# Building the diagonal convolution weights of a decoder step on the chip instead of loading them from DRAM

## The chip, the cores and the metric

The kernel runs on 8 NeuronCores of one Trainium2 chip. Every core runs the same program on its own slice of the batch (one prompt sequence of 2048 tokens and 16 sample sequences of 4 tokens), and all read the same weights. The metric is the device time of the slowest core in microseconds (us). Each core has five engines with an instruction stream of their own: PE (matrix multiply, with its weight loads shown as PEld), DVE (VectorE), ACT (ScalarE), POOL (GpSimd) and SP (which here only issues DMAs). They meet through semaphores.

## The reference, cut to what matters

One layer: retention (branch A), a Conformer convolution module (branch B) and a cross-attention into a memory (branch C), gated, merged and projected, then a feed-forward net. The change touches the depthwise convolution of branch B alone, 31 taps over 1024 channels:

```python
def _conformer_conv(glu_in, conv_buf, conv_w, conv_b, ln_g, ln_b, w_conv_out):
    a, gt = jnp.split(glu_in, 2, axis=-1)
    u = a * jax.nn.sigmoid(gt)
    ext = jnp.concatenate([conv_buf.astype(u.dtype), u], axis=1)
    y = lax.conv_general_dilated(ext, conv_w[:, None, :].astype(u.dtype), (1,), 'VALID',
                                 dimension_numbers=('NWC', 'WIO', 'NWC'),
                                 feature_group_count=D_CONV) + conv_b
    ...
```

## The kernel before

Each core works through the prompt in four tiles of 512 tokens (`prompt_tile`, ti = 0 to 3) and then through its 64 sample rows (`sample_pass`). A tile goes through these stages, in this order in the program of every engine: A_qk (queries and keys, rotated by DVE and POOL), A_vg (values, the swish gate and the gate of branch A: six weight blocks, `tm_block`), A_ret (retention in four chunks of 128 tokens), B_conv (GLU and convolution), B_ln and C_xa (cross-attention, normalization), B_out, merge_out, the feed-forward net.

**Weights.** A weight block is a 1024x512 piece of a matrix. `WStream.get` (L434) gives it one of four buffers (`wbuf`). The first time a block is used, POOL issues a DMA that reads 2 MB of f32 from DRAM and casts it to 1 MB of bf16 on its way (L445); SP then stores the bf16 copy to a scratch tensor in DRAM (L451, `scr_w`). In the later tiles and in the sample pass, SP loads that copy (L442). So only tile 0 pays for the f32 reads. A load is placed two blocks ahead of its use in the program (`look` = 2); it has to wait until PE has used the buffer's block of four before and until that block's store has landed. The blocks are numbered here by their scratch tensors: 4 to 9 are those of A_vg, 10 and 11 the GLU blocks of channel chunks 0 to 3, 12 and 13 those of chunks 4 to 7, 14 and 15 the first two of C_xa.

**The convolution.** For each of 8 chunks of 128 channels, PE accumulates 31 matmuls, one for each tap: the stationary operand is a 128x128 diagonal matrix that holds the tap's 128 weights, the moving operand the shifted input `uT`. The host writes all these diagonals out as `dgw`, 8 x 128 x 31 x 128 f32. A second `WStream`, `DG`, with two buffers (`dgbuf`, 31x128 bf16 in each partition) and `look` = 1, brings them in as it does the weights: in tile 0 from DRAM by POOL with a cast (2 MB read for each chunk), with a store to `scr_dg` by SP; afterwards from `scr_dg` by SP. The load of chunk cc waits until PE has done the matmuls of chunk cc - 2, which used the same buffer.

The stage is written so that PE does the GLU of the next chunk ahead of the convolution of this one:

```python
        glu_stage(0)
        for cc in range(8):
            if cc + 1 < 8:
                glu_stage(cc + 1)
            conv_stage(cc)
```

**What sets the order.** Every engine runs its instructions in program order, and so does every queue of DMA issues: a DMA that waits holds back whatever its engine issues after it. A dependency is a semaphore wait that `Sched.analyze` derives from named tokens. An instruction of DVE also waits for an earlier one of DVE itself, if that is at most three instructions back and wrote the same token (L140).

## Time and profile before

| | |
|---|---|
| time, median of 2 runs | 2458.73 us (2449.78 and 2467.68) |
| the profiled execution, time | 2465.28 us |
| its span on the slowest core, core 5 | 2463.7 us (all cores: 2431.6 to 2463.7) |
| PE busy | 1884.1 us, 76% |
| DVE busy | 693.8 us, 28% |
| ACT busy | 755.1 us, 31% |
| POOL busy | 351.8 us, 14% |
| DMA queue q1 (issued by SP), share of 16 engines | 37.4%, 321.99 MB |
| DMA queue q0 (issued by POOL), share of 16 engines | 20.6%, 83.53 MB |

The span is what one core's trace covers from its first to its last instruction. All rows below are of core 5. A busy share is a mean over stages that are bound by different things, so the stages of tile 0, the only ones that the change touches, are read one by one in time: in this execution A_vg lies at about 136 to 203 us, A_ret at 203 to 252 us and B_conv at 252 to 375 us. The MB of a queue count the bytes written, so a load that casts f32 to bf16 reads twice as much as it counts.

### The profile page before, as it was taken

The numbers are of one execution on the slowest core, as the hardware profiler recorded it, in microseconds if no ns is written. First come the engines' busy times: TensorE is split into PE (matmuls) and PEld (weight loads), VectorE is DVE, ScalarE is ACT, GpSimd is POOL, SyncE is SP. The second block draws the span as 40 slices with busy tenths as digits, with TensorE's granted clock in tenths as the row PEclk, the third lists the DMA queues.
The fourth block names the chain that finished last, engine by engine and source line by source line (L and its number), as shares of the span: only waits on it lengthen the run. The fifth ranks groups of instructions, "written<-read, shape, count | busy, mean of one in ns | idle before, by whom it ended". The sixth has DMA issues, their size and how long they took to land.

```text
span 2463.7 us, 29879 instructions; the slowest of 8 cores (2431.6 to 2463.7 us)
## 1 busy us (share of the span) xinstructions
PE 1884.1 (76%) x9605; PEld 930.4 (38%) x9605; DVE 693.8 (28%) x1447; ACT 755.1 (31%) x1254; POOL 351.8 (14%) x377
## 2 busy tenths in 40 slices
PE   4475977877886988999599899959988954436565
PEld 2233333433343434444344344433434422224343
DVE  1214103320423033333502332450143223333202
ACT  1114114321143153323414432251243113434222
POOL 2142003100330021006001200510030001000120
PEclk9688999898997999999799999979999975555667
DMA  9599799999630242554024245412532458779766
GB/s 169 138 185 195 151 188 221 202 195 217 211 137 34 101 154 103 176 191 167 22 101 152 106 143 184 175 69 101 191 134 103 154 179 263 245 265 310 247 229 244
DMA packets 132292, 415.81 MB, mean 169 GB/s; under 512 B 9006, under 2 KB 79022, under 8 KB 105900
## 3 DMA queue, kind: packets, MB, share of 16 engines
q1 hardware_dynamic: 66732, 321.99, 37.4%
q0 software_dynamic: 63104, 83.53, 20.6%
q10 hardware_dynamic: 2304, 8.39, 1.0%
q8 instruction: 81, 1.33, 0.2%
q14 instruction: 71, 0.58, 0.1%
HBM read 389.40 MB, written 80.73 MB: 191 GB/s over the span
## 4 chain that ended last, share of the span: by engine, by line
PE 57%; DMA 21%; ACT 7%; DVE 7%; issue 5%; POOL 1%; DVEq 0%; SPq 0%; ACTq 0%; POOLq 0%
PE ps L421 55%; ACT arena L406 6%; DMA arena<-ck 3%; DMA arena<-w_dn 3%; DMA arena<-sret 3%; DVE arena L412 2%; DVE arena L409 2%; DMA arena<-scr_w 2%; DMA arena<-w_in 2%; PE ps L424 2%; DMA srs<-arena 1%; DMA arena<-w_up 1%; DMA arena<-xp 1%; DMA arena<-dgw 1%; DVE arena L684 1%
## 5 line engine op out<-in xcount | busy, mean ns | idle before, releaser
L421 PE MATMUL ps<-arena 128*128 128x512 bf16 (+8 forms) x8756 | 1796.4, 368 | 413.7 <-ACT arena L406 148.7
L421 PEld LDWEIGHTS ps<-arena 128*128 128x128 bf16 (+2 forms) x8756 | 849.0, 108 | 1345.0 <-issue 630.2
L406 ACT ACTIVATE arena<-arena 128x1 f32<-128x1 f32 (+11 forms) x548 | 366.8, 688 | 651.9 <-DVE arena L409 135.0
L409 DVE TENSOR_TENSOR arena<-ps,arena 128x512 f32<-128x512 f32 (+5 forms) x438 | 245.4, 589 | 971.8 <-ACT arena L406 589.5
L406 ACT ACTIVATE arena<-ps 128x512 f32<-128x512 f32 (+4 forms) x464 | 253.1, 557 | 732.2 <-PE ps L421 711.0
L409 POOL TENSOR_TENSOR arena<-arena 128x512 f32<-128x512 f32 (+5 forms) x242 | 258.7, 1082 | 863.6 <-DVE arena L827 444.6
L412 DVE SCALAR_TENSOR_TENSOR arena<-ps,arena 128x256 f32<-128x256 f32 (+3 forms) x301 | 160.8, 546 | 278.4 <-ACT arena L406 257.2
L424 PE MATMUL ps<-arena 128*128 128x128 bf16 (+3 forms) x848 | 107.2, 282 | 142.6 <-ACT arena L406 136.7
L424 PEld LDWEIGHTS ps<-arena 128*128 128x128 bf16 (+3 forms) x848 | 85.7, 136 | 164.6 <-issue 160.8
L406 ACT ACTIVATE arena<-ps,arena 128x256 bf16<-128x256 bf16 (+3 forms) x108 | 54.9, 523 | 247.2 <-PE ps L421 244.3
L412 DVE SCALAR_TENSOR_TENSOR arena<-arena,ps 128x512 f32<-128x512 f32 x128 | 86.0, 686 | 99.5 <-PE ps L421 93.9
L406 ACT ACT_TABLE_LOAD x56 | 71.8, 1283 | 53.6 <-DVE arena L416 26.6
L946 POOL DMA_DIRECT2D yp<-arena x16 | 8.8, 548 | 522.7 <-DVE arena L418 510.3
L418 DVE TENSOR_SCALAR arena<-arena 128x1 f32<-128x1 f32 (+1 forms) x53 | 7.9, 149 | 132.7 <-ACT arena L406 132.6
L409 DVE TENSOR_TENSOR arena<-arena,ps 128x512 f32<-128x512 f32 x64 | 43.7, 683 | 3.3
L1086 POOL DMA_DIRECT2D srs<-arena x16 | 14.2, 890 | 128.0 <-DVE arena L1066 107.0
L1146 DVE CAST arena<-arena 128x1024 bf16<-128x1024 f32 x16 | 11.2, 697 | 66.1 <-DMA arena<-cv 57.7
L684 DVE BATCH_NORM_STATS2 arena<-ps 128x6 f32<-128x256 f32 x64 | 27.5, 430 | 5.0
L412 DVE SCALAR_TENSOR_TENSOR arena<-arena 128x1024 f32<-128x1024 f32 (+2 forms) x18 | 22.1, 1225 | 14.7 <-ACT arena L406 14.7
L445 POOL DMA_DIRECT2D arena<-dgw x8 | 7.0, 875 | 120.2 <-PE ps L421 107.0
L827 DVE RECIPROCAL arena<-ps 128x1 f32<-128x1 f32 x64 | 10.3, 161 | 47.6 <-PE ps L421 47.6
L1159 DVE COPY arena<-ps 128x1024 bf16<-128x1024 bf16 x32 | 21.2, 664 | 3.0 <-PE ps L424 1.4
(49 smaller groups left out, 157.2 us busy)
## 6 DMA issues: line engine op xcount, KB each, us to landing
arena<-scr_w SPq DMA_DIRECT2D x164, 1024.0 KB, 5.8
scr_w<-arena SPq DMA_DIRECT2D x40, 1024.0 KB, 10.1
arena<-scr_dg SPq DMA_DIRECT2D x32, 992.0 KB, 5.4
arena<-w_in POOLq DMA_DIRECT2D x20, 1024.0 KB, 21.1
arena<-sret SPq DMA_DIRECT2D x16, 1024.0 KB, 9.4
srs<-arena POOLq DMA_DIRECT2D x16, 1024.0 KB, 7.1
arena<-ck SPq DMA_DIRECT2D x32, 512.0 KB, 5.4
arena<-cv SPq DMA_DIRECT2D x32, 512.0 KB, 5.8
```

The lines of the kernel that those rows point to most:

```text
L406: S.op("act", lambda e: e.activation(out, in_, func, **kw), r, w)
L409: S.op(eng, lambda e: e.tensor_tensor(out, a, b, op), r, w)
L412: S.op("dve", lambda e: e.scalar_tensor_tensor(out, in0, scalar, in1, op0, op1), r, w)
L418: S.op(eng, lambda e: e.tensor_scalar(out, in0, s1, s2, op0, op1), r, w)
L421: S.op("pe", lambda e: e.matmul(out, lhsT, rhs, start=start, stop=stop), r, w)
L424: S.op("pe", lambda e: e.transpose(out, in_, ident), r, w)
L684: S.op("dve", lambda e, h=h, bo=bo: e.bn_stats(stt[:, h, :], PS[bo][:, (h % 2) * HD:(h % 2 + 1) * HD]), [("ps", bo)], ["stt"])
L827: S.op("dve", lambda e, rden=rden, bo=bo: e.reciprocal(rden, PS[bo][:, HD:HD + 1]), [("ps", bo)], [("s_rden", hh)])
L946: S.dma("pool", lambda e, yo=yo, c=c: e.dma_start(out=yp[t0 + c * 128:t0 + (c + 1) * 128, :], in_=yo), r=[("xs", c % 2)], w=[("o_yp", ti, c)])
L1086: S.dma("pool", lambda e, s=s, p3=p3: e.dma_start(out=srs[s].rearrange("h (e p) v -> p (h e) v", p=128), in_=S32s[p3]), r=[("S32s", p3)], ...
L1146: S.op("dve", lambda e, par=par: e.tensor_copy(vaugs[par][:, 0, :, 0:HD], vst[0].rearrange("p (h d) -> p h d", h=NH)), [("vst", 0)], [("va ...
L1159: S.op("dve", lambda e, bt=bt, par=par, nch=nch: e.tensor_copy(kTs_[par][:, :, nch * 128:(nch + 1) * 128], PSB[bt].rearrange("p (a b) -> p ...
```

## The change

The host no longer writes the diagonals. It hands over the bare taps, arranged by channel (`cwcol`, 128 x 248 f32, 124 KB), which SP loads with the other constants; every engine's first instruction waits for these. In tile 0, among the blocks of A_vg, `build_diag(cc)` writes the 31 diagonals of one chunk into `dgbuf[cc % 2]`: 31 DVE instructions, each the 128x128 bf16 identity times a column of taps, one f32 scalar for each partition. SP then stores the buffer to `scr_dg`. All eight chunks are built and stored in A_vg, two after the two value blocks, four after the two swish gate blocks and two after the two blocks of the branch gate; since each buffer serves four chunks, the build of chunk cc waits for the store of chunk cc - 2. In B_conv of tile 0 the diagonals are then loaded from `scr_dg` by SP, as they were in the later tiles before. The tiles 1 to 3 and the sample pass load what they loaded.

```diff
-    dgw = din("dgw", [8, 128, CW, 128])
+    cwcol = din("cwcol", [128, 8 * CW])
...
+    cwt = A.tile([8, CW], F32)
...
+    S.dma("sp", lambda e: e.dma_start(out=cwt, in_=cwcol.rearrange("p (a b) -> p a b", a=8)), w=["c_cw"])
...
+    def build_diag(cc):
+        dst = dgbuf[cc % 2]
+        tok = ("dg", cc % 2)
+        for jt in range(CW):
+            TS("dve", dst[:, jt, :], ident_b, cwt[:, cc, jt:jt + 1], None, ALU.mult, None, [], [tok])
+        sap = nc.dram_tensor("scr_dg_%d" % cc, [128, CW, 128], BF16, kind="Internal").ap()
+        DG.scr[("dg", cc)] = sap
+        S.dma("sp", lambda e: e.dma_start(out=sap, in_=dst), r=[tok], w=[("scr", "dg", ("dg", cc))])
...
             tm_block(w_in, 0, 2048 + j * 512, vcons)
+            if ti == 0:
+                build_diag(j)
...
             tm_block(w_in, 0, 3072 + j * 512, gcons)
+            if ti == 0:
+                build_diag(2 + 2 * j)
+                build_diag(3 + 2 * j)
...
             tm_block(w_in, 0, 7168 + j * 512, g0cons)
+            if ti == 0:
+                build_diag(6 + j)
...
-            ds_ = DG.get(dgw[cc], ('dg', cc))
+            ds_ = DG.get(None, ('dg', cc))
```

On DVE, at the end of A_qk and the start of A_ret of tile 0, before the change (`ps` is a PSUM bank, `arena` the SBUF; the L409 rows of 128x512 are the last of the rotation, those of 128x128 the masked scores of A_ret's first chunk, one for each head):

```order
L409 TENSOR_TENSOR arena<-ps3,arena 128x512 [waits sem_pool]
L409 TENSOR_TENSOR arena<-ps2,arena 128x512
L409 TENSOR_TENSOR arena<-ps0,arena 128x128 [waits sem_pe,sem_act]
L409 TENSOR_TENSOR arena<-ps1,arena 128x128 [waits sem_pe,sem_act]
L409 TENSOR_TENSOR arena<-ps2,arena 128x128 [waits sem_pe,sem_act]
```

The same place after the change, where TENSOR_SCALAR is one tap's diagonal and `ring_sp` a store of SP (the lines between the third build and the last are left out):

```order
L411 TENSOR_TENSOR arena<-ps2,arena 128x512
L418 TENSOR_SCALAR arena<-arena 128x128
L418 TENSOR_SCALAR arena<-arena 128x128 [waits sem_dve] x30
L418 TENSOR_SCALAR arena<-arena 128x128 [waits ring_sp_0]
...
L418 TENSOR_SCALAR arena<-arena 128x128 [waits ring_sp_7]
L411 TENSOR_TENSOR arena<-ps0,arena 128x128 [waits sem_pe,sem_act]
```

The 248 diagonals stand between the rotation and the first scores of A_ret, and 30 of each 31 wait for the one before them.

On SP, the stores of A_vg's blocks and what follows them in tile 0, before the change (`ring_pool` is the landing of a load that POOL issued):

```order
L451 DMA scr_w_7<-arena 128x4096 [waits ring_sp_1,ring_pool_5]
L451 DMA scr_w_8<-arena 128x4096 [waits ring_sp_2,ring_pool_6]
L451 DMA scr_w_9<-arena 128x4096 [waits ring_sp_3,ring_pool_7]
L451 DMA scr_w_10<-arena 128x4096 [waits ring_sp_4,ring_pool_0]
L451 DMA scr_w_11<-arena 128x4096 [waits ring_sp_5,ring_pool_1]
L451 DMA scr_dg_0<-arena 128x3968 [waits ring_sp_6,ring_pool_4]
```

The same place after the change, from block 7 on (the stores of chunks 0 to 3 stand above it in the same manner), down to the first load of B_conv:

```order
L453 DMA scr_w_7<-arena 128x4096 [waits ring_sp_6,ring_pool_5]
L471 DMA scr_dg_4<-arena 128x3968 [waits ring_sp_7,sem_dve]
L471 DMA scr_dg_5<-arena 128x3968 [waits ring_sp_0,sem_dve]
L453 DMA scr_w_8<-arena 128x4096 [waits ring_sp_1,ring_pool_6]
L471 DMA scr_dg_6<-arena 128x3968 [waits ring_sp_2,sem_dve]
L453 DMA scr_w_9<-arena 128x4096 [waits ring_sp_3,ring_pool_7]
L471 DMA scr_dg_7<-arena 128x3968 [waits ring_sp_4,sem_dve]
L453 DMA scr_w_10<-arena 128x4096 [waits ring_sp_5,ring_pool_0]
L453 DMA scr_w_11<-arena 128x4096 [waits ring_sp_6,ring_pool_1]
L444 DMA arena<-scr_dg_0 128x3968 [waits ring_sp_7,ring_sp_0,ring_sp_2]
```

The stores of the diagonals moved up between those of the weight blocks, each behind a wait for DVE, and the first loads of `scr_dg` follow the store of block 11.

## Rows read from the trace of the kernel before

**Rows 1.** The page, 40 slices of the span: share of DMA busy, tenths.
```profile
DMA  9599799999630242554024245412532458779766
```

**Rows 2.** Sums over three stretches of tile 0: A_vg, A_ret, B_conv.
```profile
core 5: us, PE busy (x) PEld busy (x) DVE busy (x) ACT busy (x) POOL busy (x), PEclk, DMA share, GB/s
136.80:203.90 67.10, 50.77 (x208) 21.18 (x208) 0.00 (x0) 17.08 (x28) 25.64 (x24) 0.87 1.09 195
203.90:252.60 48.70, 23.82 (x155) 15.01 (x153) 32.25 (x91) 25.99 (x56) 4.50 (x5) 0.79 0.95 184
252.60:375.20 122.60, 104.68 (x436) 44.67 (x435) 8.24 (x14) 24.59 (x40) 8.73 (x10) 0.96 0.89 174
```

**Rows 3.** Chain of work, 280 to 330 us: start, length, what.
```profile
289.28 28.07 DMA arena<-dgw
```

**Rows 4.** Waits of PE in B_conv: us in total, times, longest.
```profile
PE ps L421 <- DMA arena<-dgw: 9.4, 1, 9.4
```

**Rows 5.** Timeline of PE in B_conv: start, length, instruction, [idle before <-releaser].
```profile
302.71 5.41 PE L421 MATMUL ps<-arena 128*128 128x512 f32 x20 [0.93 <-ACT arena L406]
317.49 8.53 PE L421 MATMUL ps<-arena 128*128 128x512 bf16 x31 [9.37 <-DMA arena<-dgw]
326.94 12.11 PE L421 MATMUL ps<-arena 128*128 128x512 f32 x51 [0.93 <-ACT arena L406]
339.99 12.11 PE L421 MATMUL ps<-arena 128*128 128x512 f32 x51 [0.93 <-ACT arena L406]
```

**Rows 6.** Timeline of DVE from A_qk to A_ret.
```profile
134.89 1.89 DVE L409 TENSOR_TENSOR arena<-ps,arena 128x512 f32<-128x512 f32 x3 [0.97 <-PE ps L421]
203.91 0.29 DVE L409 TENSOR_TENSOR arena<-ps,arena 128x128 bf16<-128x128 f32 x1 [67.12 <-ACT arena L406]
```

**Rows 7.** DVE instructions by form: busy us, mean ns of one | idle before.
```profile
L409 DVE TENSOR_TENSOR arena<-ps,arena 128x512 f32<-128x512 f32 x226 | 145.8, 687 | 322.3 <-PE ps L421 277.7 <-ACT arena L406 44.5
L412 DVE SCALAR_TENSOR_TENSOR arena<-ps,arena 128x256 f32<-128x256 f32 x128 | 58.5, 483 | 38.6 <-ACT arena L406 28.0 <-DVE arena L827 9.9
L409 DVE TENSOR_TENSOR arena<-ps,arena 128x256 bf16<-128x256 f32 x4 | 1.7, 425 | 7.4 <-PE ps L424 7.2
L418 DVE TENSOR_SCALAR arena<-arena 128x1 f32<-128x1 f32 x50 | 7.4, 149 | 120.9 <-ACT arena L406 120.9
L416 DVE TENSOR_SCALAR arena<-arena 128x64 f32<-128x64 f32 x1 | 0.2, 195 | 0.1
L416 DVE TENSOR_SCALAR arena<-arena 128x512 f32<-128x512 f32 x4 | 1.7, 427 | 0.4
```

**Rows 8.** Timeline of DVE in A_ret: two instructions, the second waiting for the first.
```profile
214.79 0.18 DVE L686 BATCH_NORM_AGGREGATE arena<-arena 128x2 f32<-128x6 f32 x1
215.07 0.43 DVE L684 BATCH_NORM_STATS2 arena<-ps 128x6 f32<-128x256 f32 x1
```

**Rows 9.** Timeline of PE: the last block of A_vg.
```profile
193.93 8.75 PE L421 MATMUL ps<-arena 128*128 128x512 bf16 x32 [4.03 <-DMA arena<-w_in]
```

**Rows 10.** The page: SP's queue, and the stores of weight blocks (us to landing).
```profile
q1 hardware_dynamic: 66732, 321.99, 37.4%
...
scr_w<-arena SPq DMA_DIRECT2D x40, 1024.0 KB, 10.1
```

**Rows 11.** DMA of `scr_dg`, stores and loads together.
```profile
DMA to landing us min/median/max: 4.1/5.5/13.7
```

**Rows 12.** Timeline of POOL in A_vg: the last load in it, and the next two.
```profile
192.06 0.92 POOL L445 DMA_DIRECT2D arena<-w_in  x1
...
204.85 1.84 POOL L445 DMA_DIRECT2D arena<-w_in  x2
```

**Rows 13.** POOL instructions by form.
```profile
L409 POOL TENSOR_TENSOR arena<-arena 128x512 f32<-128x512 f32 x96 | 120.8, 1265 | 179.3 <-DVE arena L409 89.7 <-ACT arena L406 88.1 <-POOL arena L409 0.9
```

**Rows 14.** Timelines of POOL and of DVE in the key and value projection of the memory.
```profile
57.22 0.90 POOL L445 DMA_DIRECT2D arena<-w_in  x1
```
```profile
57.97 0.43 DVE L557 CAST arena<-arena 128x512 bf16<-128x512 f32 x1 [1.35 <-ACT arena L406]
```

More of the change, by code:

```diff
@@ L346, in build @@
     S.op("dve", lambda e: e.memset(ones_f, 1.0), w=["c_ones"])
-    CONST = ["c_identf", "c_identb", "c_cv", "c_rowb", "c_mask", "c_masks", "c_css", "c_ones", "c_sel"]
+    CONST = ["c_identf", "c_identb", "c_cv", "c_cw", "c_rowb", "c_mask", "c_masks", "c_css", "c_ones", "c_sel"]
     NSLOT = 4
@@ L1262, in sample_pass @@
                     tp[:, 0:NS].rearrange("p (a b) -> p a b", a=SB), ALU.mult), [("ps", ba), tt], [("ext", cc)])
-                ds_ = DG.get(dgw[cc], ('dg', cc))
+                ds_ = DG.get(None, ('dg', cc))
                 by = bank()
@@ L1417, in host_consts @@
     cw = np.asarray(inp["conv_w"][0], f32)
-    dgw = np.zeros((8, 128, CW, 128), f32)
-    ar = np.arange(128)
-    for cc in range(8):
-        dgw[cc, ar, :, ar] = cw[:, cc * 128:(cc + 1) * 128].T
-    c["dgw"] = dgw
+    c["cwcol"] = np.ascontiguousarray(cw.reshape(CW, 8, 128).transpose(2, 1, 0).reshape(128, 8 * CW))
     return c
```

## The prediction

> **What bounds the kernel now.** I read first where DMA is busy. The slices of 61.6 us show it at nine tenths for much of the first 600 us, tile 0, and lower later [rows 1]: only there are weights read as f32. The change touches nothing outside tile 0, so the rest of the argument stays there. The sums by stage [rows 2] say what each bound is. In A_vg (136.8 to 203.9 us) the DMA share is 1.09: DMA is full, PE computes 50.8 of 67.1 us, and DVE does nothing at all. In A_ret it is DVE and ACT that take turns (32 and 26 of 48.7 us). In B_conv PE computes 104.7 of 122.6 us.
>
> Then the wait that the change removes. The chain of work goes through one load of dgw for 28.07 us [rows 3], which looks like the prize. It isn't: the chain counts the load from its issue, and PE had other work for most of that time. PE's waits in B_conv hold a single entry for dgw, 9.4 us, once [rows 4], and in PE's timeline it stands before the matmuls at 317.49 us, chunk 4 [rows 5]. The other seven chunks are in time.
>
> **What it gives back.** PE's rhythm is one chunk in 339.99 - 326.94 = 13.05 us (GLU of the next chunk, convolution, statistics). The chunk with the wait takes 326.94 - 302.71 = 24.23 us [rows 5]: 9.4 us of waiting and about 1.7 us more for 31 matmuls that take 8.53 us just behind it. So the gain is 24.23 - 13.05 = 11.2 us, if the reload from scratch is in time. That load is issued when PE has finished chunk 2, at 289.3 us [rows 3], and wanted when PE is through at 302.71 + 5.41 = 308.1 us [rows 5]: 18.8 us of cover against landings of `scr_dg` of 5.5 us in the middle and 13.7 at most [rows 11]. The wait is gone, then; if a landing took over 18.8 us, it would come back by the excess. In the queue of SP this load stands behind the stores of blocks 12 and 13, whose data has landed long before.
>
> **What the builds cost.** 248 DVE instructions stand between the rotation, whose last row ends at 134.89 + 1.89 = 136.8 us, and A_ret's first score at 203.91 us: a hole of 67.12 us [rows 6]. What fits in it is free; what does not delays A_ret, since these scores are needed by PE for its next matmuls, and PE, ACT and DVE then take turns. So the question is the time from one build instruction to the next, and the hole allows 67.1 / 248 = 0.271 us.
>
> The trace has no TENSOR_SCALAR of this shape, and I make its price of three parts. (1) Fixed time and elements: 64 f32 elements take 195 ns and 512 take 427, so (427 - 195) / 448 = 0.52 ns for an element, and 195 - 33 = 162 ns fixed [rows 7]. Against it, TENSOR_TENSOR takes (687 - 425) / 256 = 1.02 ns for an element: this form runs at double rate in f32. For 128 bf16 elements I take half of 0.52 ns again, 33 ns; bounds are 66 ns (the f32 row as it is) and 131 ns (the TENSOR_TENSOR row). (2) The scalar: in these rows it is a constant of the instruction, in the change it is a column in SBUF. The nearest pair is SCALAR_TENSOR_TENSOR of 256 elements with such a column, 483 ns, against TENSOR_TENSOR, 425 ns: 58 ns more [rows 7]. The lower bound is nothing. (3) Each waits for the one before it, which wrote the same token. Such a pair in A_ret leaves 215.07 - 214.79 - 0.18 = 0.10 us between end and start [rows 8].
>
> The sum is 162 + 33 + 58 + 100 = 353 ns, 10.9 us for a chunk and 87.5 us for all: DVE is free at 136.8 + 87.5 = 224.3 us, 20.4 us after it is wanted. Bounds: 149 + 100 = 249 ns (the row of one element, nothing for the rest: 61.8 us, inside the hole) and 162 + 131 + 58 + 100 = 451 ns (111.8 us, 44.7 us late).
>
> The Trainium skill has a shorter price: "VectorE: DVE Perf Modes", on the TRN2 errata, gives 58 + FD/Accel cycles at 0.96 GHz for SBUF to SBUF. That would be 94 ns here, an estimate of mine from that table, and with the 100 ns between two the builds would take 48 us and vanish in the hole. The row of a single element, 149 ns, is already longer [rows 7], so the trace disagrees and the row decides; the same page reports a longer fixed part as measured.
>
> **Stores and queues.** A chunk's build waits for the store of the chunk two before. A 1 MB store in tile 0 takes 10.1 us to land [rows 10], and the build of the chunk between takes 10.9 us: hidden, just. If the builds were faster, the store would set the pace instead.
>
> The eight stores, 0.97 MB each, move from B_conv into A_vg, where DMA is full. SP's queue moves 321.99 MB in 37.4% of 2463.7 us, 2.9 us of all engines for 1 MB [rows 10]. Those of chunks 0 to 3, built by 147.7, 158.6, 169.5 and 180.4 us at 10.9 us each, come ahead of A_vg's last weight block, so that block lands about 4 x 2.9 / 1.09 = 10.7 us later, and PE, which ends A_vg at 193.93 + 8.75 = 202.7 us [rows 9], ends it at 213.4 us. That lies under the builds, which end at 224.3 us. Without this cover it would cost its 10.7 us itself.
>
> Behind a store that waits for DVE, SP holds the stores of weight blocks, and POOL's loads of four blocks later wait for these. The worst is the store of block 9 behind that of chunk 6, which is built at 136.8 + 7 x 10.9 = 213 us: it lands at 223 us, and the load of block 13, issued at about 205.8 us before [rows 12], goes out then. PE wants it for chunk 4's GLU, at about 289 us plus the shift, so 60 us cover it. POOL has nothing else to issue meanwhile, since the loads of dgw are gone. The first reloads follow at about 225 us and are wanted after A_ret, 50 us later. The 124 KB of `cwcol` at the start are 0.4 us of DMA.
>
> **Sum.** +20.4 + 0.4 - 11.2 = +9.6 us. After B_conv each load of a weight block waits for PE to free a buffer, so the shift passes on unchanged to the end. The profiled execution took 2465.28 us and would take 2474.9; it lies 6.6 us above the median of the two runs, 2458.73 us. From the median the forecast is 2468 us.
>
> **The rivals.**
> - *The queue sets A_vg's end, not DVE.* If the scalar column costs nothing, an instruction takes 295 ns in all, 73.2 us, and DVE is done at 210 us; then A_vg's late block (213.4) and the store in the ring of two decide, 10.7 us late. Net 10.7 + 0.4 - 11.2: 2459 us. For it: TENSOR_SCALAR with a column does not occur before. Against: 58 ns in a pair of forms with 128 and 4 instances.
> - *DVE and POOL block each other.* POOL does 16 TENSOR_TENSOR in A_vg (four for each of the four gate blocks), 1.265 us each [rows 13]. If DVE stands still in each, less the 0.1 us it waits anyway, that is 16 x 1.165 = 18.6 us more: DVE is free at 243 us, and the total is 2468 + 18.6 = 2487 us. In the trace a CAST of DVE at 57.97 us lies beside an issue of a weight load by POOL at 57.22 us, and neither is longer than its like (0.43, 0.90) [rows 14]; none lies beside a TENSOR_TENSOR of POOL. "SBUF — State Buffer", section "Who interferes with whom", in the Trainium skill states that tensor_scalar in its two-port modes and GpSimd exclude each other for a whole instruction, whoever starts first; this trace neither shows nor excludes it for POOL's arithmetic.
> - *One element at a time.* At 451 ns the delay is 44.7 us and the time 2458.7 + 44.7 + 0.4 - 11.2 = 2493 us. This is the way to slower: the builds break even at (67.1 + 10.8) / 248 = 0.314 us from one to the next, and the kernel is 2% (49 us) slower from (67.1 + 10.8 + 49.2) / 248 = 0.512 us. For it: no 16-bit row of this form; against: the f32 rows run at double rate.
> - *All of it fits.* At 0.249 us and with stores that take nothing from the loads, only the gain is left: 2448 us. Against it stands the full DMA of A_vg.
>
> A change that doesn't do what it says is part of these: the diagonals still go through DRAM, and only the f32 read is saved, which PE felt once.
>
> **How the numbers follow.** Chances: the forecast 0.42, the queue 0.18, the blocking 0.2, one element at a time 0.1, all fits 0.06, worse than any 0.04. The likeliest gives 2468 us; its own range, with f32's 66 ns in place of 33 (+8.2 us) and the runs' scatter of 9 us to either side, is 2459 to 2485. The range that holds the cases but the last reaches from 2448 to 2493 us. Over 2%, about what a measurement of this kernel can tell from no change, means 49 us: nothing in the profile gives that much back (11.2 us is all that PE waits for), so faster has 0.01; slower needs 0.512 us for each build or two of the rivals together, 0.04; within 2% is 0.95.
>
> **What would show it.** In the new profile: no wait of PE for `scr_dg` in B_conv of tile 0 and 13.05 us between its chunks; TENSOR_SCALAR of about 0.25 us, 0.35 us from start to start, longer beside POOL's TENSOR_TENSOR if these block each other; DVE's first score at about 224 us where it was 203.9; PE's last block of A_vg before that; B_conv's end about 9 us later than at 375 us. I am wrong if DVE is done before A_vg's last block, if builds wait visibly for stores, or if a weight load in A_ret or B_conv becomes the new wait.

## The result, and the profile after

The changed kernel takes 2496.12 us (median of 11 executions) against 2460.77 us of the kernel before on the same chip: 1.0145 times as long, with a 95% interval of 1.0115 to 1.0175. That is 36 us slower. In some executions of any kernel here the cores of one die, or of both, show a lower granted clock and take longer; the ratios leave these out, and the means of the others are 2493.4 and 2457.8 us. The change stays under 2%, to which I had given 0.95, but lies 3 us above my range (2448 to 2493), and the shift is +36 us where I had forecast +9.6. The profiled execution took 2492.26 us, its span is 2490.7 us on core 4, and all rows below are of that core unless another is named.

The sums over the three stretches of tile 0 (A_vg up to the last build, A_ret, B_conv) answer to [rows 2]; columns as there.

```profile
core 4: us, PE busy (x) PEld busy (x) DVE busy (x) ACT busy (x) POOL busy (x), PEclk, DMA share, GB/s
141.90:251.10 109.20, 48.18 (x204) 20.59 (x208) 82.05 (x249) 18.36 (x30) 27.56 (x25) 0.75 0.95 202
251.10:297.00 45.90, 20.94 (x133) 14.24 (x135) 29.63 (x82) 22.52 (x47) 0.88 (x1) 0.65 0.55 137
297.00:413.00 116.00, 107.15 (x446) 46.51 (x454) 11.07 (x23) 26.71 (x45) 3.50 (x4) 0.99 0.62 153
```

The first stretch has grown from 67.1 to 109.2 us and now holds 82 us of DVE, where there was none. PE does about the same work in it as before, and DMA, at 0.95, has less to do for the time. The last stretch is shorter.

The waits of PE, first from the rotation to A_ret, then from the end of A_ret, where the 7.5 us lie, to the end of B_conv (us in total, times, longest), answer to [rows 4]:

```profile
PE ps L423 <- DVE arena L411: 42.1, 1, 42.1
PE ps L423 <- DMA arena<-w_in: 20.9, 6, 7.8
...
PE ps L423 <- DVE arena L414: 7.5, 1, 7.5
PE ps L423 <- ACT arena L408: 7.4, 8, 0.9
PE ps L423 <- DVE arena L411: 0.9, 1, 0.9
```

No wait for a diagonal is left in B_conv. One wait of 42.1 us for DVE is new, ahead of the first matmul of A_ret that needs the scores. PE's timeline in B_conv has the even rhythm of [rows 5], 13.04 us for a chunk, also where the wait for `dgw` stood:

```profile
338.60 12.11 PE L423 MATMUL ps<-arena 128*128 128x512 f32 x50 [0.93 <-ACT arena L408]
351.64 12.11 PE L423 MATMUL ps<-arena 128*128 128x512 f32 x50 [0.93 <-ACT arena L408]
364.68 12.11 PE L423 MATMUL ps<-arena 128*128 128x512 f32 x50 [0.93 <-ACT arena L408]
```

DVE's timeline shows what fills the hole of [rows 6]: the end of the rotation, the first builds, the last ones, and A_ret's first scores right behind them.

```profile
140.05 1.89 DVE L411 TENSOR_TENSOR arena<-ps,arena 128x512 f32<-128x512 f32 x3 [0.97 <-PE ps L423]
141.86 3.26 DVE L418 TENSOR_SCALAR arena<-arena 128x128 bf16<-128x128 bf16 x5
...
248.76 2.43 DVE L418 TENSOR_SCALAR arena<-arena 128x128 bf16<-128x128 bf16 x7
251.11 0.88 DVE L411 TENSOR_TENSOR arena<-ps,arena 128x128 bf16<-128x128 f32 x4
```

From the first build to the first score are 109.2 us, 0.440 us for each of 248, where I had 0.353. The instructions by form say why, in the whole stretch and then from 217 to 248 us, where POOL computes nothing (busy us, mean ns of one | idle before):

```profile
L418 DVE TENSOR_SCALAR arena<-arena 128x128 bf16<-128x128 bf16 x248 | 82.2, 333 | 27.1 <-DVE arena L418 1.6 <-DMA scr_dg<-arena 0.2
...
L418 DVE TENSOR_SCALAR arena<-arena 128x128 bf16<-128x128 bf16 x86 | 22.0, 258 | 9.3 <-DVE arena L418 0.5
```

There a build takes 258 ns and leaves 9.3 / 86 = 0.108 us to the next, about as priced. The mean of all is 333 ns. The rest is in single rows: two builds, and the POOL instructions beside them.

```profile
187.70 1.28 DVE L418 TENSOR_SCALAR arena<-arena 128x128 bf16<-128x128 bf16 x1
...
210.86 5.47 DVE L418 TENSOR_SCALAR arena<-arena 128x128 bf16<-128x128 bf16 x1
```

```profile
187.67 1.25 POOL L411 TENSOR_TENSOR arena<-arena 128x512 f32<-128x512 f32 x1 [6.40 <-ACT arena L408]
...
210.41 0.92 POOL L447 DMA_DIRECT2D arena<-w_in  x1 [7.66 <-ACT arena L408]
211.35 4.91 POOL L411 TENSOR_TENSOR arena<-arena 128x512 f32<-128x512 f32 x4
```

The first build begins 0.03 us behind a product of POOL and ends 0.06 us behind it. The second begins during an issue of a weight load and ends at 216.33 us, when four products of POOL in a row are through at 216.26. These builds stand still while POOL computes, the second one through four products in a row. Counted over the eight cores, 19 of the 248 builds lie beside a TENSOR_TENSOR of POOL and take 1184 ns in the mean, which is 17.5 us more than alone; 11 lie beside DMA issues of POOL alone and take 435 ns, 2.0 us more.

**Where the time went.** Means over the eight cores of the two profiled executions: the rotation ends 1.9 us later, the hole on DVE grows from 65.0 to 109.0 us (+44.0), the stretch from A_ret's first statistics to the first reciprocal of C_xa falls from 161.5 to 151.3 us (-10.2), all the rest together differs by -2.1, and the end moves from 2447.9 to 2481.5 us (+33.6).

### The profile page after: what moved, and what is told of

Read it like the earlier page. It is cut to its first block, busy times and chain, and to the rows that moved or that the text cites. A ratio compares the mean times of both kernels' runs of the same rounds, so it can differ in the third digit from the quotient of the medians.

```text
span 2490.7 us, 30235 instructions; the slowest of 8 cores (2467.0 to 2490.7 us)
## 1 busy us (share of the span) xinstructions
PE 1877.5 (75%) x9466; PEld 934.9 (38%) x9605; DVE 775.9 (31%) x1695; ACT 753.7 (30%) x1254; POOL 345.0 (14%) x369
## 4 chain that ended last, share of the span: by engine, by line
PE 56%; DMA 20%; DVE 9%; ACT 7%; issue 6%; DVEq 1%; POOL 0%; SPq 0%; ACTq 0%; POOLq 0%
PE ps L423 55%; ACT arena L408 6%; DVE arena L418 3%; DMA arena<-w_dn 3%; DMA arena<-w_up 2%; DMA arena<-sret 2%; DMA arena<-scr_w 2%; DVE arena L414 2%; DVE arena L411 2%; DMA arena<-cv 2%; PE ps L426 1%; DMA srs<-arena 1%; DMA scr_w<-arena 1%; DMA arena<-xp 1%; DMA arena<-ck 1%
## 5 line engine op out<-in xcount | busy, mean ns | idle before, releaser
L423 PE MATMUL ps<-arena 128*128 128x512 bf16 (+9 forms) x8617 | 1788.7, 368 | 445.5 <-ACT arena L408 141.6
L418 DVE TENSOR_SCALAR arena<-arena 128x128 bf16<-128x128 bf16 (+1 forms) x270 | 87.0, 324 | 29.8 <-DVE arena L418 1.6
L408 ACT ACT_TABLE_LOAD x56 | 71.8, 1283 | 62.8 <-DVE arena L418 37.2
L447 POOL DMA_DIRECT2D arena<-w_in x20 | 17.9, 897 | 180.9 <-PE ps L423 127.9
L1164 DVE CAST arena<-arena 128x1024 bf16<-128x1024 f32 x16 | 11.2, 697 | 65.7 <-DMA arena<-cv 60.7
L845 DVE RECIPROCAL arena<-ps 128x1 f32<-128x1 f32 x64 | 10.3, 160 | 47.2 <-PE ps L423 47.2
(48 smaller groups left out, 155.5 us busy)
## 6 DMA issues: line engine op xcount, KB each, us to landing
scr_w<-arena SPq DMA_DIRECT2D x40, 1024.0 KB, 10.3
arena<-w_in POOLq DMA_DIRECT2D x20, 1024.0 KB, 18.6
```

What stands on the lines that cost most here:

```text
L408: S.op("act", lambda e: e.activation(out, in_, func, **kw), r, w)
L418: S.op(eng, lambda e: e.tensor_scalar(out, in0, s1, None, op0), r, w)
L423: S.op("pe", lambda e: e.matmul(out, lhsT, rhs, start=start, stop=stop), r, w)
L447: op = S.make_dma("pool", lambda e: e.dma_start(out=dst, in_=src, max_dma_last_dim=2048), w=[(self.tok, slot)])
L845: S.op("dve", lambda e, rden=rden, bo=bo: e.reciprocal(rden, PS[bo][:, HD:HD + 1]), [("ps", bo)], [("s_rden", hh)])
L1164: S.op("dve", lambda e, par=par: e.tensor_copy(vaugs[par][:, 0, :, 0:HD], vst[0].rearrange("p (h d) -> p h d", h=NH)), [("vst", 0)], [("va ...
```

## The experiments

All start from the changed kernel, and each ratio is to the kernel before, timed on the same chip. From "The first two chunks early" on, a diff shows the step from the version that its paragraph builds on. Two theories were to be told apart. **DVE sets A_ret's start**: the builds, drawn out by POOL, are what PE waits for. **The stores set it**: eight stores of 1 MB ahead of A_vg's last weight blocks in a DMA that is full. "Hole" is the time on DVE from the last rotation product to A_ret's first score, and "B_conv" the time from A_ret's first statistics to C_xa's first reciprocal, both as means over the cores of the profiled execution, in us:

| kernel | hole (least to most) | B_conv | ratio, 95% interval |
|---|---|---|---|
| before | 65.0 (63.2 to 67.2) | 161.5 | |
| the change | 109.0 (108.3 to 109.9) | 151.3 | 1.0145, 1.0115 to 1.0175 |
| no wait between builds | 86.7 (79.4 to 94.0) | 155.5 | 1.0126, 1.0066 to 1.0185 |
| half of POOL's products | 100.8 (100.0 to 101.8) | 150.2 | 1.0113, 1.0059 to 1.0168 |
| one tap built, all stored | 86.1 (80.2 to 92.2) | 150.5 | 1.0124, 1.0072 to 1.0176 |
| one instruction a chunk | 87.0 (81.5 to 90.4) | 155.1 | 1.0062, 1.0024 to 1.0100 |
| all built, one tap stored | 108.9 (108.2 to 110.0) | 150.9 | 1.0136, 1.0106 to 1.0166 |
| one tap built, one stored | 65.7 (62.8 to 67.7) | 150.7 | 0.9980, 0.9959 to 1.0002 |
| built in B_conv, one instruction | 65.0 (60.6 to 67.4) | 155.3 | 0.9971, 0.9954 to 0.9988 |
| built in B_conv, 31 instructions | 63.6 (61.9 to 64.5) | 162.8 | 0.9982, 0.9958 to 1.0006 |
| built in B_conv, one instruction, the first two chunks early | 63.9 (61.5 to 66.6) | 151.0 | 0.9959, 0.9943 to 0.9974 |
| built everywhere, nothing stored | 63.3 (60.8 to 65.9) | 151.0 | 0.9985, 0.9961 to 1.0008 |
| f32 identity | 116.4 (116.0 to 117.1) | 151.2 | |
| stored in the last tile | 63.4 (60.7 to 66.3) | 154.2 | 0.9955, 0.9916 to 0.9994 |

Hole and B_conv tell these kernels apart better than the ratio does. Behind C_xa's first reciprocal, where most of these edits change nothing, the profiled executions take from 2069.9 us (the change) to 2082.6 (no wait between builds), and 2072.8 before, in the mean over the cores; so the end of one execution does not show what an edit of 10 us does.

**No wait between the builds.** A token of its own for each tap, so that no build waits for the one before it.

```diff
-            TS("dve", dst[:, jt, :], ident_b, cwt[:, cc, jt:jt + 1], None, ALU.mult, None, [], [tok])
+            TS("dve", dst[:, jt, :], ident_b, cwt[:, cc, jt:jt + 1], None, ALU.mult, None, [], [tok + (jt,)])
```

> Edit to the changed kernel: each of the 31 taps of a chunk has a token of its own, so that a build instruction no longer waits for the one before it; the store waits for all of them. In the changed kernel's trace the 248 builds take 109.3 us: 248 x 0.362 us alone, plus 19.5 us in which 28 of them lie beside an instruction of POOL. Where two followed each other without a wait there, they stood 0.17 us apart. If the serial wait and the length of 248 instructions is what overflows the hole of DVE (theory S), a chunk takes 31 x 0.17 = 5.3 us, the ring of two stores sets the pace (about 10 us each), DVE is done at about 142 + 2 x 5.3 + 6 x 10 = 213 us instead of 251, and the time falls by about 38 us to 2458. If POOL holding DVE off is the larger part (theory L alone), the 19.5 us stay and show as gaps or long builds; with the stores pacing they are partly covered, and the time is 2458 to 2478. If the stores in a full DMA make A_vg late whatever DVE does (theory Q), A_ret cannot start before PE's last block of A_vg, at 209 us in the changed kernel: the time is not below 2454.

The builds by form, and PE's waits from the rotation to A_ret, on core 1:

```profile
L418 DVE TENSOR_SCALAR arena<-arena 128x128 bf16<-128x128 bf16 x248 | 48.8, 288 | 30.5 <-DMA scr_dg<-arena 30.5
...
PE ps L423 <- DMA arena<-w_in: 39.9, 5, 10.8
PE ps L423 <- DVE arena L411: 16.3, 4, 8.0
```

The builds are fast now, 48.8 us for all, and what idles before them is a wait for stores. Counted from the rotation, A_ret comes 22 us sooner than in the change, but 22 us later than before: PE waits 39.9 us for weights. None of the three expected times came; a second bound lay under the first. The ratio falls by less than the hole does: B_conv is 4 us longer here (the last section shows on which cores) and the time behind it 13 us longer, for which nothing here shows a cause.

**Half of POOL's products left out.** In tile 0's branch gate ACT writes the gate straight into `merged`, and POOL's eight products there are not done (the branch gate alone stands for the product of the two gates, so the result differs).

```diff
             def g0cons(c, b, j=j):
...
+                if ti == 0:
+                    ACT(mg, PS[b], AF.Sigmoid, [("ps", b)], [("mg", c, 2 * j), ("mg", c, 2 * j + 1)])
+                    return
```

> Edit to the changed kernel: in tile 0 the eight multiplications of POOL for the gate of branch A are left out; ACT writes the sigmoid over the product instead, so the gate replaces the swish term there and the outputs of tile 0 are not the reference's. POOL does 8 of its 16 multiplications in A_vg, and those left out lay beside the builds of chunks 4 and 5. Theory L: each of the eight held DVE for about 1.1 us, so the builds take 9 us less (100 instead of 109 us), no build of 5.5 us is left, and the time falls by 9 us to about 2487. Theory S or Q (POOL has no part in it): the builds take 109 us as before and the time stays at 2496.

```profile
L418 DVE TENSOR_SCALAR arena<-arena 128x128 bf16<-128x128 bf16 x248 | 73.2, 297 | 28.3 <-DVE arena L418 1.6 <-DMA scr_dg<-arena 1.3
```

The builds by form, on core 2: 297 ns in the mean instead of 333. With half of the products the extra time beside them is half, 8.5 us instead of 17.5, and the hole is 8.2 us shorter. POOL's products do hold DVE, each for about 1.1 us of its 1.26 (17.5 us for 16). In the end time the 8 us do not stand out from the scatter.

**One tap built, all stored.** 8 builds instead of 248, with both buffers zeroed at the start (so 30 of 31 taps are missing from the convolution).

```diff
-        for jt in range(CW):
+        for jt in range(1):
             TS("dve", dst[:, jt, :], ident_b, cwt[:, cc, jt:jt + 1], None, ALU.mult, None, [], [tok])
```

> Edit to the changed kernel: only the first of the 31 taps of each chunk is built; both buffers are zeroed once at the start, so 30 of 31 taps are left out of the convolution (the matmuls run all the same, and the stores and loads move the same bytes). DVE's share of the change is gone and the DMA's share stays. Theory Q: the stores alone make A_vg end 10.7 us later than in the kernel before, the gain in B_conv of 11.2 us cancels it, and the time is about 2460, that of the kernel before. If the stores cost nothing (they run beside PE's work), the time is about 2450, the gain alone. If DVE's builds were not the cause of the delay, the time stays near 2496.

The waits of PE from the rotation to A_ret, and the DMA issues from 140 to 240 us (KB each, median us to landing), on core 0:

```profile
PE ps L423 <- DMA arena<-w_in: 41.6, 5, 14.4
...
arena<-w_in POOLq DMA_DIRECT2D x8, 1024.0 KB, 39.0
scr_dg<-arena SPq DMA_DIRECT2D x8, 992.0 KB, 16.4
```

Theory Q's 2460 us and the 2450 of stores that cost nothing were both missed. The ratio, 1.0124, comes near the 2496 us that I had written for "the builds are not the cause", but for other reasons: with almost no work of DVE left the hole is 86.1 us, because the loads of weights take 39 us in the median to land, and the zeroing adds to the time. The same stretch of the kernel before, on core 5, has

```profile
arena<-w_in POOLq DMA_DIRECT2D x7, 1024.0 KB, 21.5
```

The zeroing costs 8 us at the start (the rotation ends at 148.6 us instead of 140.7), which the ratio contains and the hole doesn't.

**One instruction a chunk.** The 31 builds as one TENSOR_TENSOR of 128x3968, identity and taps both broadcast.

```diff
-        for jt in range(CW):
-            TS("dve", dst[:, jt, :], ident_b, cwt[:, cc, jt:jt + 1], None, ALU.mult, None, [], [tok])
+        S.op("dve", lambda e: e.tensor_tensor(
+            dst, ident_b.unsqueeze(1).broadcast_to([128, CW, 128]),
+            cwt[:, cc, :].unsqueeze(2).broadcast_to([128, CW, 128]), ALU.mult), [], [tok])
```

> Edit to the changed kernel: the 31 instructions of a chunk become one TENSOR_TENSOR of 128x3968 elements, the identity repeated 31 times against the taps repeated 128 times. At 1.02 ns for an element and 163 ns fixed it takes 4.2 us for a chunk, 34 us for all, which fits the hole of 63 to 67 us even with POOL beside it. Theory S: A_ret starts when PE is through with A_vg or when the ring of two stores lets the last build go, at about 209 to 213 us instead of 251, and the time is 2454 to 2460. Theory L as a matter of all DVE instructions: the 16 multiplications of POOL still add up to 19 us, which the hole holds, so the time is the same and the trace shows builds longer than 4.2 us. If neither count nor length of the builds is the cause, the time stays near 2496.

```profile
L467 DVE TENSOR_TENSOR arena<-arena 128x3968 bf16<-128x3968 bf16 x8 | 36.0, 4506 | 37.2 <-DMA scr_dg<-arena 37.2
```

DVE's instructions by form on core 6: all builds take 36 us, and again what idles before them is the store. The hole is 87.0 us, as with one tap, and the ratio of 1.0062 misses the expected 2454 to 2460 us. In three kernels in which DVE's work is short the hole is 86 to 87 us; the price of the stores would explain it, and the next two kernels try that.

**Stores taken away.** The two remaining cases of the four: the change with stores and reloads of one tap only, and the same with one tap built. The convolution reads stale taps in both.

```diff
-        S.dma("sp", lambda e: e.dma_start(out=sap, in_=dst), r=[tok], w=[("scr", "dg", ("dg", cc))])
+        S.dma("sp", lambda e: e.dma_start(out=sap[:, 0:1, :], in_=dst[:, 0:1, :]), r=[tok], w=[("scr", "dg", ("dg", cc))])
...
+                if self.tok == "dg":
+                    sap, dst = sap[:, 0:1, :], dst[:, 0:1, :]
```

All built, one tap stored:

> The change with stores and reloads of scr_dg cut to one of 31 taps: the DVE work of the change is left, the stores are gone (the convolution then uses stale taps). If DVE's builds alone set A_ret's start in the changed kernel: the first statistics at 250 to 262 us, within 7 us of the changed kernel, ratio 1.008 to 1.015. If the stores in a full DMA set it: 240 us or earlier, ratio 1.005 or less.

One tap built, one stored:

> One tap built and one tap stored and reloaded: neither DVE work nor stores in A_vg (the convolution uses stale taps). If builds and stores are all that delays A_ret: first statistics at 211 to 218 us as before, the wait for chunk 4 gone, ratio 0.995. If something else of the change delays it (the loads that start earlier, the order of the queues): later than 220 us, ratio 1.00 or above.

The waits of PE up to A_ret, first of the one (core 6), then of the other (core 2):

```profile
PE ps L423 <- DVE arena L411: 60.5, 3, 51.1
PE ps L423 <- DMA arena<-w_in: 13.0, 6, 4.3
```

```profile
PE ps L423 <- DVE arena L411: 17.4, 5, 8.0
PE ps L423 <- DMA arena<-w_in: 16.2, 5, 4.9
```

The four cases are plain: neither 65.7, the stores alone 86.1 (+20.4), the builds alone 108.9 (+43.2), both 109.0. With all built and one tap stored the first statistics come at 262.5 us, at the edge of the expected 250 to 262, and the ratio lies in its range. The two delays do not add, the longer one covers the other. In the changed kernel DVE sets A_ret's start, and the stores cost nothing there; take DVE's delay away, and 20 us of stores come up. With neither the hole is that of the kernel before. Its first statistics are late, at 224.8 us against an expected 211 to 218, by the zeroing (rotation's end at 149.1). Without those 8 us its ratio would be about 0.998 - 8/2470 = 0.995, as expected; that correction is worked out, not run.

**Another place.** The builds move into B_conv of tile 0, one chunk ahead, into the buffer that the convolution reads, and each chunk is stored from there; nothing is reloaded in tile 0. Once with one instruction a chunk (as above), once with the 31.

```diff
         def conv_stage(cc):
-            ds_ = DG.get(None, ('dg', cc))
+            if ti == 0:
+                ds_ = cc % 2
...
         for cc in range(8):
             if cc + 1 < 8:
+                if ti == 0:
+                    build_diag(cc + 1)
                 glu_stage(cc + 1)
```

One instruction:

> Builds moved out of A_vg into tile 0's B_conv, one chunk ahead, as one TENSOR_TENSOR of 128x3968 a chunk, straight into the buffer that the convolution reads (no reload in tile 0), each chunk stored from there. If the place is what cost (DVE's hole in A_vg and the full DMA there): A_ret's first statistics at 211 to 218 us as before, a build of 4.3 to 5.4 us fits into each chunk's 13.05 us, the wait for chunk 4 is gone: 11 us less than the kernel before, ratio 0.995. If builds and stores cost wherever they are (the stores then meet the weight loads of B_conv, as they met those of A_vg): the 11 us are eaten, ratio 1.00 or above.

31 instructions:

> The same place with the change's own 31 TENSOR_SCALAR a chunk: 31 x 0.362 = 11.2 us of DVE in a rhythm of 13.05 us. If only the place cost, ratio 0.995 as with one instruction a chunk, since GLU's product is wanted only one chunk later. If DVE's work as such delays (11.2 us of builds ahead of GLU's product, held up by POOL's issues): rhythm over 13.05 us, some 8 x 1 to 3 us more, ratio 1.00.

The one wait of PE for DVE as B_conv starts, in the first (core 2) and in the second (core 4):

```profile
PE ps L423 <- DVE arena L411: 3.9, 1, 3.9
```

```profile
PE ps L423 <- DVE arena L411: 10.3, 1, 10.3
```

The hole is that of the kernel before, and the first is faster: 0.9971, between the expected 0.995 and 1.00. What is lost against 151 us in B_conv stands in these rows: chunk 0 is built ahead of the first GLU product, 4.3 or 11.2 us of DVE, of which PE waits 3.9 or 10.3. For the 31 instructions that is nearly all (162.8 - 155.3 = 7.5 against 10.3 - 3.9 = 6.4 us): the later chunks are hidden by the rhythm.

**The first two chunks early.** From the version with one instruction a chunk in B_conv: the buffers of the first two chunks are free in A_vg, so these are built behind the two value blocks; all stores stay in B_conv, and `cwcol` is loaded behind the other constants, with only the builds waiting for it.

```diff
             tm_block(w_in, 0, 2048 + j * 512, vcons)
+            if ti == 0:
+                build_diag(j)
```

> As the version with one TENSOR_TENSOR a chunk in B_conv, but chunks 0 and 1 are built behind A_vg's two v blocks (both buffers are free there, nothing is stored in A_vg), all stores go out in B_conv, and the load of cwcol stands behind the other constants. If the 4 us that B_conv was still longer there than in the change came from the build ahead of its first GLU product: B_conv's stage at 151 instead of 155 us, some 14 us less than the kernel before less 2 for the start, ratio 0.994 to 0.9955. If they came from the stores or from builds in B_conv: 155 us as there, ratio 0.997.

B_conv takes 151.0 us, PE waits 0.9 us for DVE at its start, and the ratio is 0.9959, interval 0.9943 to 0.9974: faster than the kernel before by 10 us (6 to 14 by the interval), just short of the smallest gain that I expected, 0.9955. That is about the wait for `dgw`, with no loss in A_vg or B_conv left to see.

**Nothing stored.** From there on, all tiles and the sample pass build their chunks.

```diff
-            if ti == 0:
-                ds_ = cc % 2
...
-            else:
-                ds_ = DG.get(None, ('dg', cc))
+            ds_ = cc % 2
...
+                if cc + 2 < 8:
+                    build_diag(cc + 2)
```

> No diagonal goes through DRAM at all: every tile and the sample stage builds its chunks, one TENSOR_TENSOR each, two chunks ahead where the buffers are free. If the stores of tile 0 and the reloads of the later tiles are hidden (PE waits for none of them): as with the stores, 0.994 to 0.9955, and tiles 1 to 3 unchanged at 77 to 80 and 152 to 154 us. If the 4.3 us of DVE a chunk come into the way of the later tiles, where DMA is not the bound: up to 8 x 3 us for each, ratio over 1.00.

The waits of PE for the product ahead of the convolution of the sample pass, first here (core 7), then with the first two chunks early (core 0):

```profile
PE ps L423 <- DVE arena L1274: 17.8, 8, 4.9
```

```profile
PE ps L423 <- DVE arena L1289: 8.4, 8, 1.4
```

Tiles 1 to 3 are unchanged, as expected of hidden reloads: from C_xa's first reciprocal in tile 0 to the issue of the last store of the sample state (`srs`) it is 1790 us here and 1792 with the first two chunks early. But the time from that issue to the end grows from 286.1 us, with the first two chunks early, to 293.5: I had put each build of the sample pass ahead of the next chunk's product in DVE's program, and there PE has too little work to cover it.

**Stored in the last tile.** All four tiles build their chunks, the sample pass reloads again, and only tile 3 stores.

```diff
-            if ti == 0:
+            if ti == NTILES - 1:
                 DG.i += 1
```

> Builds as one TENSOR_TENSOR a chunk in all four tiles (chunks 0 and 1 behind the v blocks of A_vg, the others in B_conv), the stores go out in the last tile instead of the first, for the sample stage, which reloads as before. If the 9 us that the version without any store lost behind tile 3 came from the builds in the sample stage (PE waited there 18.0 us for DVE's product instead of 8.6): they are back, 285 us from the last srs issue to the end, ratio 0.992 to 0.996. If the stores were what tile 0 still paid: 3 us less than the version that stores in tile 0; if they cost in the last tile too, nothing less.

The ratio is 0.9955, but its interval, 0.9916 to 0.9994, is too wide to set it apart from storing in tile 0 (0.9959). The sample pass has most of its time back (287.6 us). Whether the stores of tile 0 still cost 3 us stays open.

**The form.** The change with the identity read as f32.

```diff
-            TS("dve", dst[:, jt, :], ident_b, cwt[:, cc, jt:jt + 1], None, ALU.mult, None, [], [tok])
+            TS("dve", dst[:, jt, :], ident_f, cwt[:, cc, jt:jt + 1], None, ALU.mult, None, [], [tok])
```

> The change, with the identity read as f32 (output still bf16). If DVE is held by POOL whatever form it runs: 28 or so of the 248 builds again take 0.4 to 5 us beside POOL's instructions, the mean of these over 900 ns. If it is held only in the form of 16-bit input: all builds alike, 250 to 300 ns, also beside POOL, DVE free some 19 us earlier than in the change, A_ret's first statistics some 99 us behind the rotation instead of 118.

The builds by form, on core 6. There is one execution of this kernel, 2512.4 us, and no ratio.

```profile
L418 DVE TENSOR_SCALAR arena<-arena 128x128 bf16<-128x128 f32 x248 | 89.6, 366 | 27.0 <-DVE arena L418 1.6
```

Over the cores the builds alone take 286 ns, 31 more than from bf16, and 21 beside a product of POOL take 1134 ns: 17.3 us in all, as with bf16 (17.5). The hold does not depend on 16-bit input.

## Why the prediction was wrong

**Right.** The gain: no wait for a diagonal is left, 13.04 us a chunk, -10.2 us in the mean and -10.8 with one tap built and one stored, where I had -11.2 [rows 5]. The price of a build alone: 162 + 33 + 58 = 253 ns by [rows 7], 255 measured; the halving for bf16 was worth 33 ns, and the f32 identity shows 31. The other two parts, 162 and 58, no run separates. Between two builds 0.107 us, where I had 0.10 [rows 8]. The place: DVE sets A_ret's start, and the stores in A_vg are hidden under the builds, which the two kernels with all built show (108.9 and 109.0 us). The shift passes on to the end: behind B_conv the change takes 2069.9 us and the kernel before 2072.8.

**Wrong: the sum left POOL out.** The step that failed is the cost of the builds. I priced 248 of them at 353 ns each, as if POOL were not there, and kept "DVE and POOL block each other" as a rival with 0.2, for 18.6 us and 2487 us. It happens: 17.5 us beside the products and 2.0 beside the DMA issues. The single pair on which I leaned, a CAST beside a DMA issue [rows 14], did not show it, and could hardly: the two lie beside each other only from 57.97 us to the issue's end at 58.12, and no row that I read in the kernel before had this kind of instruction beside a product of POOL. The page "SBUF — State Buffer" of the Trainium skill, section "Who interferes with whom", said it: tensor_scalar in a two-port mode and GpSimd exclude each other for a whole instruction. The trace agrees that a build can stand still: 5.47 us for one of 0.26, through four products and not one. A rule that speaks against the change and that the rows do not contradict should have been in the sum.

**Small terms, all of one sign.** Beside the hold, three terms were too low: a step of 0.362 us instead of 0.353 (248 x 0.009 = 2.2 us), a hole of 65.0 us in the mean of the cores where I took the 67.1 of the slowest one (2.1), and a start 1.9 us later, where I had 0.4 for `cwcol`. That `cwcol` makes the start late is not shown: in the kernel with the first two chunks early only the builds wait for it, and the rotation ends no sooner, at 142.0 us against 140.7 in the change and 138.8 before, where the cores of one execution differ by 5 to 9 us. The sum is then 248 x 0.362 + 19.5 - 65.0 = +44.3 (measured +44.0), + 1.9 - 10.2 = +36, against a measured shift of 36 in the medians and 33.6 in the mean of the profiled cores. The rival's 2487 us with these small terms would have been 2493, so the top of the range, made from one rival at a time, lay where its middle should have been.

**Wrong, but covered: the stores.** I had 10.7 us for four stores ahead of the last weight block. In the change these do not show. PE's last block of A_vg, core 4:

```profile
201.01 7.07 PE L423 MATMUL ps<-arena 128*128 128x512 bf16 x31 [0.48 <-DMA arena<-w_in]
```

It ends at 208.1 us, 66.1 behind the rotation, and before it was 65.9 [rows 6, rows 9]; in the mean over the cores 63.4 and 63.7. With all built and one tap stored it is 57.0, so the stores do cost 6.4 us in the change, and something else there gives as much back; what that is was not tested. One candidate is that SP holds later blocks' stores, and so their loads, behind DVE's builds. Where the builds are short, the eight stores go out earlier and cost 20.4 us, near 8 x 2.9 = 23 us by the rate of [rows 10]. This term is the larger part of why the three kernels with a hole of 86 to 87 us were still slower than the kernel before. The rival "the queue sets A_vg's end" was right as a mechanism for them, at twice its price, and not for the change.

**The short price.** The formula in "VectorE: DVE Perf Modes" (TRN2 errata) of the Trainium skill gave 94 ns, an estimate that I worked out from it. The chip takes 255 with a column as scalar, so the rows were the better guide.

## What to carry to other kernels

An idle engine is not free room: ask which engine shares something with it and what that one does at the time, and put the price in the sum. Work put into an idle stretch is free up to the length of the stretch, and each microsecond beyond it delays a stage whose engines take turns. When a delay there is removed, look for the next one under it (here 44 us over 20 us) before calling it a gain. The same 31 instructions a chunk lengthened A_vg's hole by 44 us, and in B_conv they cost 11 (162.8 against 151.3 us): there the consumer's own rhythm covers them, and little more counts than what stands ahead of the first consumer.

## What the runs showed of the hardware

**The hold goes both ways.** With one TENSOR_TENSOR a chunk it is POOL that stands still. Rows of DVE and POOL in that kernel, core 6:

```profile
182.79 4.29 DVE L467 TENSOR_TENSOR arena<-arena 128x3968 bf16<-128x3968 bf16 x1 [10.52 <-DMA scr_dg<-arena]
187.56 4.78 DVE L467 TENSOR_TENSOR arena<-arena 128x3968 bf16<-128x3968 bf16 x1 [0.48 <-DMA scr_dg<-arena]
```

```profile
183.14 10.32 POOL L411 TENSOR_TENSOR arena<-arena 128x512 f32<-128x512 f32 x2 [0.46 <-ACT arena L408]
```

Two products that take 1.26 us each elsewhere [rows 13] take 10.32 us together, for DVE was there first. That the first to start holds the other is what the same section of "SBUF — State Buffer" in the Trainium skill says; this trace agrees. On this core it delayed nothing ahead of A_ret that the trace shows: the chain of work comes there through a weight load that POOL had issued before, at 179.17 us, and that took 35.14 us.

**A wait between neighbours costs more than it shows.** Builds that wait for the one before follow each other every 0.362 us; without the wait every 0.163, in both cases with about 250 ns shown for each. The difference, 0.2 us, is twice the visible gap.

**The granted clock differed between cores in the same stage.** In the kernel without waits between builds, cores 0 and 1 ran B_conv at a granted clock of 0.81, between the two levels of 1.2 and 2.4 GHz, and core 2 at 1.00, which is 2.4 GHz. The sums from 300 to 320 us on core 0 and on core 2, and one chunk in PE's timeline on each:

```profile
300.00:320.00 20.00, 19.07 (x69) 7.74 (x68) 1.38 (x2) 2.51 (x4) 1.75 (x2) 0.81 0.49 148
...
310.31 14.71 PE L423 MATMUL ps<-arena 128*128 128x512 f32 x51 [0.93 <-ACT arena L408]
```

```profile
300.00:320.00 20.00, 18.09 (x75) 7.97 (x76) 0.69 (x1) 3.67 (x6) 1.76 (x2) 1.00 0.97 222
...
314.00 12.12 PE L423 MATMUL ps<-arena 128*128 128x512 f32 x50 [0.93 <-ACT arena L408]
```

The same instructions take 14.71 us instead of 12.11 there, some 18 us over the stage. Before it, from 240 to 280 us, PE was busy for 17.8 us on core 0 and 19.4 on core 2, too near each other to tell them apart, and the cause stays open. In each of three kernels of the table it is a pair of neighbours that takes 163 to 169 us for B_conv while the other six take 150 to 151: cores 0 and 1 without waits between builds, 6 and 7 with one instruction a chunk, 2 and 3 when stored in the last tile, each at a granted clock of 0.81 from 300 to 320 us. That raises their means (155.5, 155.1 and 154.2) and is no effect of their edits that I could show.
